# Sample rows of the K/V products in two weight passes, and a residual sum of squares kept block by block

### What does this kernel compute?

```python
h = rmsnorm(x, p['g_mix'])
z = h @ p['w_in']
cq, ckv, kpe, rq, rk, rv, rg, sq, sk, sv = jnp.split(z, IN_SPLIT_POINTS, axis=-1)
...
x = x + mixed @ p['w_out']
x = x + memory_attend(x, mem_k, mem_v, p['g_mem_q'], p['w_mem_q'], p['w_mem_o'])
y, conv_new = conv_ffn(x, conv0, p['g_ffn'], p['w_ffn_up'], p['w_ffn_conv'], p['b_ffn_conv'], p['w_ffn_down'])
```

### Which lines change?

The 16 sample rows are copied by GpSimd into a stationary tile `xs` of 48 columns: high x in columns 0 to 15 (and once more in 16 to 31), low x in columns 32 to 47. Each block then takes two matmuls, one with the high weights and one with the low, and the result has the high part's rows at 0 to 15 and the low part's at 32 to 47. VectorE copies the latter to SBUF and adds them to the former in PSUM before ScalarE reads. The load of the "sk" weights is one transfer in place of two. In the residual, VectorE adds each squared block to a running sum as it goes; the product with ones is taken at block 1 of the next product's second part, in place of block 4. One memory score moves ahead of a wait.

```diff
-GROUP_PIECES = (4, 4, 2)
+GROUP_PIECES = (4, 4, 1)
-SUMS_AT = 4
+SUMS_AT = 1
...
+            pool.wait_ge(sk_ready, 2 * (NCHK - 1))
+            pool.wait_ge(x_split, x_pieces(NCHK - 1, 1))
+            for h in range(2):
+                kb = slice(4 * h, 4 * h + 4)
+                smp = slice(2 * P, CMAX)
+                pool.tensor_copy(xs[h][:, :, DS:XS_LOW], x_hi[1][:, kb, smp].bitcast(F32))
+                pool.tensor_copy(xs[h][:, :, 0:DS], x_hi[1][:, kb, smp].bitcast(F32))
+                pool.tensor_copy(xs[h][:, :, XS_LOW:XS_W], x_lo[1][:, kb, smp].bitcast(F32)).then_inc(x_owned, 1)
...
+            def sum_sample(n):
+
+                w = GROUP_W[("lat", "val").index(PRODUCTS[n][0])]
+                dve.wait_ge(product_done, n + 1)
+                own_v(dve.tensor_copy(low_part[:, 0:w], bank[bank_of(n)][XS_LOW:XS_W, 0:w]))
+                own_v.settle()
+                dve.tensor_tensor(bank[bank_of(n)][0:DS, 0:w], bank[bank_of(n)][0:DS, 0:w], low_part[:, 0:w],
+                                  ALU.add).then_inc(sample_summed, 1)
...
                 for n in products("lat", j):
+                    if PRODUCTS[n][2] == T_S:
+                        sum_sample(n)
                     rotate_keys(n)
...
                 if j:
                     stack_rotary(j - 1)
+                if j == NCHK - 1:
+                    sum_sample(last_of("val", j) - 1)
                 own_v.settle()
                 for n in products("sk", j):
                     copy_keys(n)
...
+            def add_square(stage, m):
+
+                dve.wait_ge(res_squared, KB * stage + m + 1)
+                if m == 1:
+                    ins = dve.tensor_tensor(x_sum, x_sq[:, 0], x_sq[:, 1], ALU.add)
+                else:
+                    own_v.settle()
+                    ins = dve.tensor_tensor(x_sum, x_sum, x_sq[:, m], ALU.add)
+                if m < KB - 1:
+                    own_v(ins)
+                return ins
...
                     dve.tensor_tensor(xo[:, m], xo[:, m], bank[RES_BANK[m]][:, 0:N], ALU.add).then_inc(res_added, 1)
-                dve.wait_ge(res_squared, KB * (stage + 1))
-                dve.tensor_reduce(x_sum, x_sq[:].rearrange("p k n -> p n k"), AX.X, ALU.add).then_inc(res_summed, 1)
+                    if m >= 2:
+                        add_square(stage, m - 1)
+                add_square(stage, KB - 1).then_inc(res_summed, 1)
...
+                    elif t == T_S:
+
+                        if kb == 0:
+                            pe.wait_ge(x_owned, 4)
+                        for k, w in enumerate((g_hi[g][:, kb], g_lo[g][:, kb])):
+                            mm = pe.matmul(bank[bank_of(n)][0:XS_W, 0:GROUP_W[g]], xs[kb // 4][:, kb % 4], w, start=first and k == 0,
+                                           stop=last and k == 1)
...
             memory_query(3)
+            memory_scores(2)
             pe.wait_ge(qm_ready, GH)
...
             turn_memory(0)
-            memory_scores(2)
             memory_scores(3).then_inc(ms_ready, 1)
```

More of the change, by code:

```diff
@@ L55 @@
 CMAX = CW[-1]
+XS_LOW = 32
+XS_W = XS_LOW + DS
 TILES = ((0, 1), (2, 3), (4, 5), (6, 7, T_S))
@@ L398, in build @@
         mv = r("mv", [P, 2, GH * P])
+        at_row = r.at
         rstd_row = r("rstd_row", [P, 2, CMAX])
+        at_half = r.at
         sq_half = r("sq_half", [P, 2, CMAX])
+        low_part = Region(at_half, 2048)("low_part", [DS, 512])
         sq_sum = r("sq_sum", [P, 2, CMAX])
@@ L422, in build @@
         row_sum = r("row_sum", [P, N_ITEMS + 2 * len(MEM_PARTS)])
+        xs = [Region(at_row, 768)("xs0", [P, KB // 2, XS_W], F32R), r("xs1", [P, KB // 2, XS_W], F32R)]
         r = Region(at_rope, rope_end - at_rope)
@@ L459, in build @@
         gains_in = sem("gains_in")
+        sample_summed = sem("sample_summed")
         consts_in, tables_in, ident_in, query_w_in, ret_in, cache_in = (
@@ L589, in _ @@
             load_group(2, 0)
-            load_group(2, 1)
             sp.wait_ge(x_rounded, 4)
@@ L789, in copy_latent @@
                 act.wait_ge(rstd_ready, j + 1)
+                if t == T_S:
+                    act.wait_ge(sample_summed, 1)
                 src = bank[bank_of(n)][0:m, 0:KVL]
@@ L801, in copy_values @@
                 act.wait_ge(rstd_ready, j + 1)
+                if t == T_S:
+                    act.wait_ge(sample_summed, 2)
                 if 2 <= t < NS - 2:
```

### What did one profiled run look like?

How to read it: one execution, slowest core, us unless ns; L and a number is a source line. 1 busy time by engine, 2 the same in 40 slices (tenths; PEclk the granted TensorE clock), 3 DMA queues, 4 the chain that set the end, 5 groups by cost and what they waited for, 6 DMA issues and landing times.

```text
span 453.3 us, 7882 instructions; the slowest of 8 cores (450.8 to 453.3 us)
## 1 busy us (share of the span) xinstructions
PE 439.0 (97%) x3081; PEld 392.4 (87%) x3081; DVE 241.5 (53%) x570; ACT 173.9 (38%) x381; POOL 43.6 (10%) x107
## 2 busy tenths in 40 slices
PE   9899999999999999999999999989999999999994
PEld 9788989897879998767666699969999999999994
DVE  1879892934923667266667531544633444344334
ACT  3773311302514166456747325355412221222224
POOL 0032300501200000100000000000100111111102
PEclk9899999999999999999999999999999999999999
DMA  7982008020036912396001005998887777875001
GB/s 180 306 261 65 30 1 283 2 90 4 0 117 215 319 48 61 104 321 243 1 1 57 37 1 164 316 335 289 286 274 257 256 258 269 273 276 187 2 0 61
DMA packets 23565, 70.87 MB, mean 156 GB/s; under 512 B 2852, under 2 KB 8134, under 8 KB 23016
## 3 DMA queue, kind: packets, MB, share of 16 engines
q1 hardware_dynamic: 23528, 70.36, 47.1%
HBM read 67.97 MB, written 2.38 MB: 155 GB/s over the span
## 4 chain that ended last, share of the span: by engine, by line
PE 82%; DVE 8%; DMA 4%; ACT 3%; issue 1%; SPq 1%; DVEq 0%; ACTq 0%
PE scores L1518 23%; PE scores L2010 19%; PE turned L2021 7%; PE turned L1518 3%; PE scores L1858 3%; PE turned L1801 2%; PE scores L1703 2%; PE bank L2021 2%; DMA g_raw<-w_lat 2%; DMA query_mask<-query_mask 2%; PE bank L1518 2%; DVE keep L1370 2%; PE scores L1628 2%; PE bank L1821 2%; PE scores L1994 1%
## 5 line engine op out<-in xcount | busy, mean ns | idle before, releaser
L2010 PE MATMUL scores<-xn,slot 128*128 128x146 f32 x704 | 91.3, 287 | 0.0
L2010 PEld LDWEIGHTS scores<-xn,slot 128*128 128x128 f32 x704 | 89.2, 189 | 0.0
L1518 PE MATMUL scores<-g_hi,x_hi 128*128 128x416 f32 (+3 forms) x144 | 55.0, 382 | 2.0 <-DVE g_lo L1085 1.9
L1063 ACT ACTIVATE conv<-ext,consts 128x146 f32<-128x146 f32 x44 | 22.2, 508 | 90.3 <-DVE ext L1480 90.3
L1518 PE MATMUL scores<-g_hi,x_lo 128*128 128x416 f32 (+3 forms) x144 | 54.3, 377 | 0.0
L1518 PE MATMUL scores<-g_lo,x_hi 128*128 128x416 f32 (+3 forms) x144 | 54.2, 377 | 0.0
L1479 DVE TENSOR_TENSOR ext<-scores,rstd_row 128x130 f32<-128x130 f32 x44 | 12.9, 294 | 68.9 <-PE scores L2010 68.8
L2021 PE MATMUL turned<-s_ffn,slot 128*128 128x146 f32 x264 | 36.5, 288 | 0.3 <-DVE s_ffn L1495 0.3
L2021 PEld LDWEIGHTS turned<-s_ffn,slot 128*128 128x128 f32 x264 | 34.1, 190 | 0.5 <-issue 0.5
L1518 PEld LDWEIGHTS scores<-g_hi,x_hi 128*128 128x128 f32 (+1 forms) x144 | 26.2, 182 | 6.9 <-issue 2.5
L1518 PEld LDWEIGHTS scores<-g_hi,x_lo 128*128 128x128 f32 (+1 forms) x144 | 26.0, 181 | 4.8
(11 more groups left out here) (343 smaller groups left out, 863.7 us busy)
## 6 DMA issues: line engine op xcount, KB each, us to landing
slot<-wstream SPq DMA_DIRECT2D x90, 512.0 KB, 6.0
g_raw<-w_val SPq DMA_DIRECT2D x4, 512.0 KB, 10.5
x_raw<-x SPq DMA_DIRECT2D x4, 512.0 KB, 9.7
mw_raw<-w_mk SPq DMA_DIRECT2D x1, 2048.0 KB, 8.6
mw_raw<-w_mv SPq DMA_DIRECT2D x1, 2048.0 KB, 13.4
g_raw<-w_lat SPq DMA_DIRECT2D x4, 416.0 KB, 9.0
x_raw<-x SPq DMA_DIRECT2D x2, 544.0 KB, 9.1
x_raw<-x SPq DMA_DIRECT2D x4, 256.0 KB, 8.4
```

What stands on the lines that cost most here:

```text
L1063: act.activation(conv[:, e, ab], ext[:, e, ab, 0:N], ACT.Identity, bias=const("b_conv", blk), scale=const("w_conv", 3 * blk)).then_inc(tap ...
L1518: mm = pe.matmul(out, l, r_, start=first and k == 0, stop=last and k == 2)
L2010: mm = pe.matmul(bank[2 * (m % 2) + ab][:, 0:N], w[:, kb], xn[:, kb], start=kb == 0, stop=kb == KB - 1)
```

### How long did it take before?

| what | value |
|---|---|
| time, median of 2 runs | 454.69 us (454.62 to 454.76) |
| the profiled execution's own time | 455.08 us |
| its span on the slowest core | 453.3 us |
| PE busy | 439.0 us, 97% of the span |
| PEld busy | 392.4 us, 87% |
| DVE busy | 241.5 us, 53% |
| ACT busy | 173.9 us, 38% |
| POOL busy | 43.6 us, 10% |
| chain that ended last | PE 82%, DVE 8%, DMA 4%, ACT 3% |

### Did it help?

Change in run time: -1.0%.

The changed kernel took 0.9897 of the time of the kernel before (95% interval 0.987 to 0.9924): 449.7 and 450.9 us against a median of 454.9 us in the same comparison, 4.7 us less at the ratio. Only these two timings with the change and nine of the kernel before stand behind that ratio, because executions in which some cores ran at a granted clock of 0.94 or lower (some 475 us with the change) are left out of all the comparisons here. In the profiled execution (449.72 us) the eight cores' spans lie between 446.5 and 447.9 us, where they were 450.8 to 453.3 us, at granted clocks of 0.996 to 0.998.

A forecast was written before the change was run, and what follows sets the result against it. The prediction took TensorE to be the bound where the change acts. It summed 3.4 us (dropped pass), 0.8 us (two residuals) and 0.2 us (memory score) to 4.4 us, giving 450.4 us, range 449.0 to 452.4.

The forecast's parts named there:

- the sample rows' dropped weight passes: K/V section, sample rows: one pass of three goes over both weight groups, 3.4 us off TensorE's chain.
- The sums on VectorE cost nothing: Sample products: VectorE's added copy and add, with ScalarE waiting for them, count nothing; results are needed only well later.
- The transfers come forward: After the sample products: the 8.91 us weight transfer moves along, since its issue waits for matmuls that end earlier.
- The strongest case against the forecast: Before the query product: bandwidth holds the transfer at 155.9 us, 3.4 us lost, about 455.3 us; no separate chance given.
- The residual's sum: Both residuals: the 2.12 us reduction shrinks to one small add; about 0.4 us comes back in each.
- One reading of the forecast: Whole K/V section and both residual sums: the chain of waits stays on TensorE's matmuls; no size of its own.
- The memory score: Before the sample's memory scores: the score taken earlier fills a 0.40 us wait, worth perhaps 0.2 us.

### Why was the prediction right, and where it was off?

The forecast was 450.4 us, in a range of 449.0 to 452.4 us, with all of the gain from TensorE; the change measured 449.7 to 450.9 us, 0.9897 of the time before.

**The main cause: the sample rows' dropped weight passes.** The forecast counted 8 x 0.231 + 8 x 0.193 = 3.4 us for one pass of three over both weight groups. The stretch of TensorE's work in which these products lie fell from 34.00 to 30.62 us, by 3.38 us. With this part of the change alone the kernel took 0.9928 of the time before, 3.3 us less, and with one pass more left out (the low weights' for the sample rows) the stretch fell by another 3.36 us. So each pass costs the kernel its full time. A matmul's time here goes by the weights that stream through: 0.188 us from one start to the next for 416 columns and 0.231 us for 512, whether 16, 48 or 128 x columns stand in the array. That is why the low part of x can stand beside the high part for nothing. The Trainium skill, page "TensorE: Matmul & The Clock Gate", section "Step-by-step: what each phase is for", says the same: one streamed column enters per cycle, so the throughput depends on the streamed columns alone. This case's trace agrees that the stationary width does not count, with 0.188 us for 16 and for 48 stationary columns at 416 streamed; a column took 0.45 ns there, a little more than the 0.42 ns of one cycle at 2.4 GHz. The weight loads of the sample rows' blocks grew from 0.09 to 0.12 us and stayed hidden behind the matmuls.

**The sums on VectorE cost nothing: right.** A copy and an add per product, 0.58 + 0.59 and 0.68 + 0.69 us, lie between the product and ScalarE's reading of it. Nothing on TensorE waits for that reading soon: the matmuls of this stretch came to 3.38 us less in the chain of waits, and the whole stretch shrank by just that. After the second sum VectorE still waited 0.38 us for the next product, and with one pass more left out, where that product was ready 1.65 us before VectorE got to it, TensorE did not wait either. GpSimd's six copies into the new stationary tile, which the forecast does not mention, ended at 98.3 us, long before their first use at 106.6 us.

**The transfers come forward: right.** The strongest case against the forecast was that the weights for the query product end when the queue's bandwidth lets them, so that the 3.4 us would come back as a wait. It did not come about: their issue hangs on matmuls that ended earlier. The stretch from the own products to the query product took 19.44 us before and 19.48 us after, and 19.65 us with one pass more left out. A wait for the last of them, 0.58 us on the slowest core after, is no new one: the same stretch took 19.0 to 20.5 us on the single cores before and 19.1 to 19.8 us after. The forecast's price for that case, 455.3 us, does not follow from its own terms: 450.4 + 3.4 + 1 us is 454.8 us.

**The residual's sum: right in kind, mis-sized.** The forecast put 0.4 us on each of the two sums, the time by which the product with ones began late. The stretches of TensorE's work that hold the two sums shrank from 10.14 to 9.66 us and from 16.79 to 16.30 us, by 0.97 us together in place of 0.8. The late start itself was sized well: the product with ones began 0.38 us later than in a stream, that is, than if it had followed the matmuls ahead of it without a wait. What the forecast left out is that the matmul behind it was late once more: it began 0.35 us after the product with ones in place of 0.25, 0.10 us in each residual. Told by the ends, as the chain of waits has it, the two matmuls with ones took 0.52 us when they began after a wait and 0.25 us in a stream, so 0.27 us come on top of 0.22 us idle. The Trainium skill, page "TensorE: Matmul & The Clock Gate", section "Step-by-step: what each phase is for", says that a single isolated matmul cannot hide its drain as those in a stream do; the 0.52 against 0.25 us of this trace fit that.

One reading of the forecast was wrong, at no cost to its sum: that the chain of waits stays on TensorE's matmuls through the whole section of the keys and values and around both residual sums. In the kernel before, the chain's first 35 us or so also go through a transfer, ScalarE and VectorE; on the last chunk's products, where the sample rows stand, it is TensorE's. Around the residual sums it left TensorE: it ran from the last matmul of the projection through VectorE's addition (0.32 us), ScalarE's two passes (0.42 and 0.22 us) and the reduction (2.13 us) to the product with ones.

Of the 1.8 us by which VectorE's last step shrank (2.12 to 0.32 us) the kernel got about half a microsecond each time, near the forecast's 0.4, since TensorE had the next product to work on meanwhile. The earlier place of the product with ones did not matter, which the forecast did not say: with it put back to block 4 and the running sum kept, the kernel took 0.9899 of the time before, the same.

**The memory score: right.** Forecast 0.2 us, measured 0.22 us in the stretch from the sample rows' memory scores to the memory's output. No run moved the score alone: the stretch is 8.70 us in the two kernels that have it in the old place and 8.46 to 8.49 us in the four that moved it, but the running sum is in just the same ones. The traces tell the two apart. From the start of this stretch VectorE's work comes at the same times in all of them, until the maximum over the last memory scores, which begins 2.33 us into the stretch in place of 2.55. That maximum reads the moved score and the one behind it. The move took 0.43 us of matmuls out of the stretch, and only 0.22 us came of it, as the maximum now waits for VectorE's copy ahead of it.

### What carries over to other kernels?

Where a split-precision product has few rows, put the high and low parts of those rows side by side in the stationary operand: it saves the streamed passes, and the addition can go to an engine with idle time, if it has some just there (here the two sums took 2.5 us and TensorE never waited for them). When shortening a step behind which the main engine waits, count only that wait, not the step: 1.8 us off the reduction gave 0.5 us. Count it from start to start, and include the instruction behind the one that waited: it was 0.10 us late once more.

### What did the runs show of the hardware?

Matmuls with 416 and 512 streamed columns began 0.188 and 0.231 us apart, with 48 stationary columns as with 128. A pair of matmuls of 146 streamed columns takes 0.25 us in a stream and 0.52 us after a wait of 0.22 us, in the chain of the profile; from its start to the start of the next matmul it is 0.25 and 0.35 us. Weight loads of 16, 48 and 128 columns took 0.09, 0.12 and 0.19 us: they grow far less than their width.
